# Four levels of 32x32 scores placed between the matmuls of the gate's projection

**Trace summary.** How to read it: one execution, slowest core, us unless ns; L and a number is a source line. 1 busy time by engine, 2 the same in 40 slices (tenths; PEclk the granted TensorE clock), 3 DMA queues, 4 the chain that set the end, 5 groups by cost and what they waited for, 6 DMA issues and landing times.

```text
span 1102.0 us, 12886 instructions
## 1 busy us (share of the span) xinstructions
PE 1048.5 (95%) x5024; PEld 443.4 (40%) x5024; DVE 252.7 (23%) x500; ACT 101.9 (9%) x159; POOL 16.5 (2%) x25
## 2 busy tenths in 40 slices
PE   8989999999999999999999899999999898999997
PEld 7665534343434343434333342434343332424342
DVE  1662431212121121212122121122121121121122
ACT  1422210001000100001000000010000000010001
POOL 1000010000000000000000000000000000000000
PEclk9989999999999999999999999999999999999998
DMA  9972788999999999999999999999999999999993
GB/s 319 387 279 100 276 339 338 394 409 410 410 409 410 410 410 409 410 410 409 410 409 410 410 410 409 410 410 409 410 409 409 410 410 410 410 410 409 410 409 149
DMA packets 118919, 420.94 MB, mean 382 GB/s; under 512 B 11794, under 2 KB 14482, under 8 KB 118899
## 3 DMA queue, kind: packets, MB, share of 16 engines
q1 hardware_dynamic: 111504, 414.21, 94.9%
q10 hardware_dynamic: 7394, 6.46, 1.9%
HBM read 419.60 MB, written 1.05 MB: 382 GB/s over the span
## 4 chain that ended last, share of the span: by engine, by line
PE 81%; DMA 16%; issue 1%; ACT 1%; DVE 0%; SPq 0%; DVEq 0%; POOL 0%
PE bank L474 80%; DMA ring<-in_w_up 15%; PE bank L744 1%; ACT work L451 1%; DMA x<-in_x 0%; SPq L270 0%; PE bank L728 0%; PE bank L479 0%; DVEq L75 0%; DVE work L805 0%; ACT work L351 0%; POOL rstd L327 0%; PE bank L610 0%; DVE hn L800 0%; DVE x L1101 0%
## 5 line engine op out<-in xcount | busy, mean ns | idle before, releaser
L474 PE MATMUL bank<-ring,work 128*64 128x512 f32 (+1 forms) x3200 | 744.0, 596 | 38.3 <-DMA ring<-in_w_up 19.7
L474 PEld LDWEIGHTS bank<-ring,work 128*64 128x64 f32 (+1 forms) x3200 | 247.0, 139 | 491.3 <-issue 489.1
L474 PE MATMUL bank<-work,which 32*128 32x512 f32 x196 | 97.2, 614 | 0.0
L474 PE MATMUL bank<-work 128*32 128x32 f32 (+3 forms) x616 | 74.6, 303 | 6.7 <-issue 4.9
L1074 DVE COPY work<-bank 128x512 f32<-128x512 f32 x16 | 11.1, 692 | 260.5 <-PE bank L474 260.5
L1048 DVE TENSOR_SCALAR work<-bank 128x512 f32<-128x512 f32 x32 | 22.1, 692 | 209.6 <-PE bank L474 209.6
L474 PEld LDWEIGHTS bank<-work,hn 128*128 128x128 f32 x544 | 62.0, 192 | 13.3 <-issue 13.0
L474 PE MATMUL bank<-work,hn 128*128 128x128 f32 x544 | 65.3, 278 | 0.1
L474 PEld LDWEIGHTS bank<-work,which 32*128 32x128 f32 x196 | 32.4, 184 | 63.3 <-issue 63.3
L474 PEld LDWEIGHTS bank<-work 128*32 128x32 f32 (+2 forms) x616 | 37.7, 147 | 44.1 <-issue 42.1
L1063 DVE TENSOR_SCALAR work<-bank 128x512 f32<-128x512 f32 x32 | 22.1, 692 | 140.8 <-PE bank L474 140.8
(11 more groups left out here) (129 smaller groups left out, 233.1 us busy)
## 6 DMA issues: line engine op xcount, KB each, us to landing
ring<-in_w_gate SPq DMA_DIRECT2D x127, 1024.0 KB, 18.3
ring<-in_w_up SPq DMA_DIRECT2D x127, 1024.0 KB, 18.4
ring<-in_w_down SPq DMA_DIRECT2D x109, 1024.0 KB, 18.4
ring<-in_w_down SPq DMA_DIRECT2D x32, 512.0 KB, 16.0
ring<-in_w_in SPq DMA_DIRECT2D x4, 2048.0 KB, 21.8
ring<-in_w_out SPq DMA_DIRECT2D x2, 2048.0 KB, 22.4
work<-in_w_down ACTq DMA_DIRECT2D x6, 512.0 KB, 6.0
ring<-in_w_in SPq DMA_DIRECT2D x2, 1024.0 KB, 9.9
```

The lines of the kernel that those rows point to most:

```text
L474: return pe.matmul(o, l, r, start=first, stop=last)
```

**Starting point.**

| what | value |
|---|---|
| time, median of 3 runs | 1104.27 us (1103.28 to 1104.56) |
| span of the profiled execution | 1102.0 us |
| PE (TensorE matmul) busy | 1048.5 us, 95% |
| PEld (weight load) busy | 443.4 us, 40% |
| DVE (VectorE) busy | 252.7 us, 23% |
| ACT (ScalarE) busy | 101.9 us, 9% |
| DMA moved | 420.94 MB, mean 382 GB/s |
| chain that ended last | PE 81%, DMA 16%, issue 1% |
| GB/s in slices 1 to 5 of 40 | 319, 387, 279, 100, 276 |
| GB/s in most of the later slices | 409 to 410 |

**Task.**

```python
h = rmsnorm(x, norm1_g[l])
proj = h @ w_in[l]
q_pre, f_pre, v_in, g_pre, u_pool = jnp.split(proj, split_at, axis=-1)
...
# hgrn2, per chunk of 64 tokens
b = jnp.cumsum(lfc, axis=2)
diff = b[:, :, :, None, :] - b[:, :, None, :, :]
decay = jnp.exp(jnp.where(causal[None, None, :, :, None], diff, -jnp.inf))
scores = jnp.einsum('bhtk,bhtsk,bhsk->bhts', qc, decay, kc)
o = o_inter + jnp.einsum('bhts,bhsv->bhtv', scores, vc)
...
gate = jax.nn.silu(g_pre)
return o * rsqrt(mean(o * o) + eps) * norm_g * gate
...
x = x + concatenate([o_rec, o_pool]) @ w_out
x = x + moe(rmsnorm(x, norm2_g), ...)      # top 4 of 32 experts, w_gate, w_up, w_down of 1024x1024
```

**Change tried.**

`tokens_first` takes a map from (token tile, k block) to a level of scores, and issues that level ahead of the matmul of that place. Levels 5, 6, 7 and 8 go ahead of k blocks 1, 3, 5 and 7 of the first token tile of the gate's projection. The arithmetic, the banks and the semaphores are those of before.

```diff
-            def tokens_first(s, name):
+            def tokens_first(s, name, between={}):
                 w = front_block(s)
                 pe.wait_ge(sem(f"front_in{s}"), 16)
                 for t in range(T):
                     for c in range(KC):
                         if c == KC - 1 and t == T - 1:
                             ins.then_inc(ring_read, 1)
+                        if (t, c) in between:
+                            score(between[t, c])
                         ins = mm(bank[t][:], hT[:, c, t * P:(t + 1) * P], w[:, c, :], c == 0, c == KC - 1)
                     ins.then_inc(ring_read if t == T - 1 else sem(name), 1)
...
             score(4)
             pe.wait_ge(sem("coarse_ready"), 4)
-            for n in range(5, 9):
-                score(n)
             pe.wait_ge(sem("v_ready"), 2)
-            tokens_first(4, "g_done")
+            tokens_first(4, "g_done", {(0, 1): 5, (0, 3): 6, (0, 5): 7, (0, 7): 8})
```

**Outcome.** Run time went down by 0.5%.

| | before | after |
|---|---|---|
| median, us | 1103.78 (1103.22 to 1104.56, 4 runs) | 1098.58 (1097.18 to 1100.08, 4 runs) |
| ratio | | 0.995, 95% interval 0.9938 to 0.9962 |
| span of the profiled execution, us | 1102.0 | 1098.1 |
| PE busy, us | 1048.5 | 1048.8 |
| GB/s in slices 1 to 5 of 40 | 319, 387, 279, 100, 276 | 318, 387, 284, 144, 268 |

The kernel became 5.2 us faster, with an interval of 4.2 to 6.8 us (the ratio's bounds times 1103.78).

The account below looks back on a forecast made before the run. TensorE was taken to set the pace where the change acts; 4.93 + 0.63 + 1.64 = 7.2 us, less 0.5 for switches and a remnant, gave 1104.3 - 6.7 = 1097.6 us, range 1095.0 to 1101.5.

Parts of the forecast that it names:

- The stop is the instruction supply: Inside the score block, TensorE stops 4.93 us after 222 small matmuls because instructions arrive late; no engine releases it.
- The new order reaches that border when the code is there: With four score levels moved apart, the same stock of instructions lasts until about 76.5 us, removing the 4.93 us.
- The clock comes back too: Behind the stop in the scores and gate's projection, a restored clock saves 0.63 and 1.64 us.
- The switches: At the switches between levels and large products, 0.5 us lost to exposed weight loads and a remnant of the stop.
- VectorE's masks still fit: Masks, ended at 84.5 us with some ten spare, end about 1 us later; TensorE comes 7 us earlier; they fit.
- The gain carries to the end: Behind the change, ring slots free earlier and the transfers awaited from 547 us start earlier with TensorE: 6.7 us kept.
- The way to the other side: Stop only moves into the projection with low clock; four switches cost 0.6 us each, 2.4 in all: 1106.7 us; 0.05 slower.

**Why the prediction was right.**

Forecast were 1097.6 us (1095.0 to 1101.5) and a clear gain; measured were 1098.58 us and a ratio of 0.995. The main cause of the gain is that TensorE no longer waits 4.93 us for its own instructions in the middle of the scores, and no longer works at a granted clock of 0.50 afterwards. The wait was that long because the transfer of 16 KB of code ran in a burst of weight loads: with those loads held back and TensorE's order untouched, the transfer came 3.0 us earlier, the wait was 1.91 us, the clock stayed at full, and the kernel took 1099.42 us against 1103.38. In the new order the code still comes in the burst, but TensorE has 7.3 us of work ahead of the place where it needs it (2.2 before), and the wait is 0.64 us.

- **The stop is the instruction supply.** Right. With 60 matmul instructions put ahead in the code, the stop moved from the 222nd to the 162nd matmul instruction of the stretch. My picture of it was too loose, though: I wrote of a stock that lasts for a time. It is a border in the code, which stands behind the same 222 matmul instructions in the old order, in the new one, and with one dense block placed later. I also wrote that the supply catches up when the transfers end. The code's own transfer came at 74.3 us, while the burst still ran (397 GB/s from 75 to 76 us), and TensorE resumed 2.4 us behind it, as in every other kernel (2.3 to 2.5 us).
- **The new order reaches that border when the code is there.** Nearly right. I put it at 76.5 us; counted from the start of level 4 it was reached 7.3 us on (I had 6.9), and the code was ready 8.0 us on, where the old order had it after 7.1. That left a stop of 0.64 us. The step took the code's arrival as fixed, and it is not: the transfer came 4.7 us behind the start of level 4 in the old order, 5.5 in the new one and 6.4 with one dense block placed later. What sets that time was not tried by itself.
- **The clock comes back too.** Right, and well sized. The terms 0.63 and 1.64 of the forecast are differences of rows of the kernel before: the 98 small instructions behind the stop took 1.60 us, where the first 222 set 0.97, and the 32 large ones 15.70 us, where 16 others took 7.03, or 14.06 for 32. The granted clock was 0.50 there. That made 2.27 us. With the clock at 1.00 behind the same block (weight loads held) the two groups took 0.53 and 1.70 us less, 2.23 us.
- **The switches.** This is the term that was mis-sized. From 7.2 us (the stop of 4.93 and 2.27 for the clock) I took off 0.5 for switches and a remnant together. The remnant alone was 0.64 us as a stop, and 0.85 in all: the level with the stop took 1.55 us from its first product to the next large one, and the others 0.70. A level put between large products cost 0.89 us: 0.70 until the next large product began, and 0.19 behind it, as four large instructions took 1.91 us until the next score where four at 0.43 (13.84 / 32 with the loads held) take 1.72. The same 64 instructions inside a dense block take 0.63 us (2.19 for 222). That is 0.26 for each of the four, about 1.0 us. So 7.2 - 0.85 - 1.0 = 5.3 us; between the start of level 4 and the first pooling product 5.24 us were gone, where I had 6.7. With one switch instead of four, 6.36 us were gone.
- **VectorE's masks still fit.** They did, though they moved further than I wrote. I had them end about 1 us later than the 84.5 us of before; they ended at 88.6 us, 4.1 later, as the last level was scored that much later. TensorE needed them at 91.9 us (95.5 before), so 3.3 us were left of 11. The rows of the kernel after:

```profile
87.40 1.23 DVE L901 COPY work<-work 32x256 f32<-32x256 f32 x4
91.91 2.84 PE L474 MATMUL bank<-work 128*128 128x128 f32 x24
```

- **The gain carries to the end.** Right. In the profiled executions the first pooling product was 3.62 us earlier, the wait for weights near 547 us 3.51 us earlier and the span 3.9 us shorter. It is not 5.24 there only because in that execution the first products, 60 us ahead of the change, ran at a lower granted clock (0.63 from 9 to 12 us, against 1.00) and level 4 began 1.62 us late. Why the clock rose later in some executions was not tried.
- **The way to the other side** (the stop only moves, with its low clock, and the switches cost 0.6 us each, 2.4 in all) did not come: the clock stayed at 1.00, and a switch cost 0.26 us. But its first half is not idle: the stop does move with the code, and with 60 matmul instructions put ahead there were two.

**What to carry to other kernels.**

In the stretch here a dense run of tiny matmuls, 222 instructions in 2.19 us, used up its instructions before the next 16 KB of them had arrived, and TensorE stood for 4.93 us. Such a stop showed as "issue" in the middle of one group of alike instructions, with no engine and no load releasing it, and behind the same number of instructions, 222 in four kernels, until code was put ahead of it (162). Count it before looking for a wait, and look at what the queues carry then: giving TensorE long instructions ahead of the place shortened it from 4.93 to 0.52 us (one dense block, later) and 0.64 us (four levels apart), and keeping bulk loads out of those microseconds to 1.91 us. Then read the clock behind the stop, which here was worth nearly half as much as the stop itself (2.27 us, 2.23 of them seen again, against 4.93).

**What the runs showed of the hardware that was not expected.**

- A transfer of 16 KB of code, on otherwise idle queues, came 1.1 us after TensorE resumed at a border, and TensorE could go on 2.3 to 2.5 us after the transfer showed. In a burst of weight loads (397 to 430 GB/s from 73 to 76 us) the same transfer came 3.0 us later than with the loads held. The small matmuls use 256 instructions in about 1.3 us (10 ns for each matmul with its weight load), so here a border in a dense stretch cost time even with idle queues: 1.91 us with the loads held.
- A stop of 1.91 us left the granted clock at 1.00; in the one of 4.93 us it fell to 0.50 while TensorE stood idle, and TensorE resumed at 76.74 us and read 0.50 until 81 us.
- Moving the code by 120 instructions, with nothing computed otherwise, made one stop of 4.93 us into two (4.41 and 1.53 us): where a border falls hangs on the code ahead of it.
